# Four waits of one transformer block re-cut: gate sums, branch sums, out's first phase and the up projection's first tiles

**Trace summary.** One profiled execution on the slowest core, in us unless ns is written; L12 is line 12 of the kernel. 1 busy time (PEld: TensorE's weight loads), 2 busy tenths in 40 slices (PEclk: granted clock), 3 DMA queues, 4 the chain that ended last, 5 costly groups with the idle time before them and its releaser, 6 DMA issues.

```text
span 4114.8 us, 68265 instructions
## 1 busy us (share of the span) xinstructions
PE 3953.5 (96%) x27684; PEld 3181.8 (77%) x27684; DVE 1903.4 (46%) x4410; ACT 933.2 (23%) x2376; POOL 909.6 (22%) x754
## 2 busy tenths in 40 slices
PE   8999989989999999989989999999999999999999
PEld 3667678878885676678878887878877788888877
DVE  5666665465413666665465413232334432223343
ACT  4233321112101223321112101232322112223220
POOL 0123325434431122314434442000110000011000
PEclk9999999999999999999999999999999999999999
DMA  3111102222222111102212222211112121121122
GB/s 127 32 37 42 41 17 83 92 62 92 83 91 77 37 42 47 32 17 95 87 62 87 88 87 68 61 52 57 57 52 61 58 67 57 52 62 57 60 59 67
DMA packets 70375, 257.90 MB, mean 63 GB/s; under 512 B 7808, under 2 KB 7936, under 8 KB 69808
## 3 DMA queue, kind: packets, MB, share of 16 engines
q1 hardware_dynamic: 68160, 246.42, 19.2%
q10 hardware_dynamic: 1904, 7.11, 0.5%
HBM read 249.31 MB, written 4.19 MB: 62 GB/s over the span
## 4 chain that ended last, share of the span: by engine, by line
PE 92%; DVE 5%; issue 1%; DVEq 1%; ACT 1%; ACTq 0%; DMA 0%; PEld 0%; PEldq 0%; SPq 0%
PE ps L2393 31%; PE ps L1505 27%; PE ps L2349 9%; PE ps L1524 2%; PE ps L1608 2%; PE ps L887 2%; PE ps L1668 2%; PE ps L843 2%; PE ps L2360 1%; PE ps L1627 1%; PE ps L2408 1%; PE ps L877 1%; PE ps L2422 1%; PE ps L1029 1%; PE ps L930 1%
## 5 line engine op out<-in xcount | busy, mean ns | idle before, releaser
L1505 PE MATMUL ps<-xT,ring 128*128 128x264 f32 (+2 forms) x3392 | 782.7, 386 | 0.0
L1505 PEld LDWEIGHTS ps<-xT,ring 128*128 128x128 f32 (+1 forms) x3392 | 632.9, 190 | 111.1 <-issue 10.8
L2393 PE MATMUL ps<-arena,ring 128*128 128x256 f32 x1856 | 433.1, 381 | 10.8 <-DVE arena L2730 5.5
L2393 PEld LDWEIGHTS ps<-arena,ring 128*128 128x128 f32 x1856 | 353.4, 191 | 60.5 <-DVE arena L2730 6.3
L2349 PE MATMUL ps<-xT,ring 128*128 128x512 f32 x864 | 385.6, 601 | 7.2 <-ACT xT L2556 6.3
L2393 PE MATMUL ps<-arena 128*128 128x256 f32 x1536 | 361.6, 380 | 0.0
L2349 PEld LDWEIGHTS ps<-xT,ring 128*128 128x128 f32 x864 | 163.0, 192 | 211.0 <-issue 209.9
L1505 PE MATMUL ps<-arena,ring 128*128 128x264 f32 (+1 forms) x1408 | 318.2, 384 | 6.0 <-DVE arena L1989 3.6
L2393 PEld LDWEIGHTS ps<-arena 128*128 128x128 f32 x1536 | 292.5, 190 | 40.0
L1505 PEld LDWEIGHTS ps<-arena,ring 128*128 128x128 f32 x1408 | 264.7, 190 | 50.7 <-DVE arena L1989 5.2
L2266 POOL TENSOR_TENSOR arena<-ring 128x512 f32<-128x512 f32 (+1 forms) x120 | 142.3, 1186 | 719.5 <-DMA ring<-in_weights 596.3
(11 more groups left out here) (385 smaller groups left out, 5922.9 us busy)
## 6 DMA issues: line engine op xcount, KB each, us to landing
ring<-in_weights SPq DMA_DIRECT2D x459, 512.0 KB, 3.6
arena<-skew_dram ACTq DMA_DIRECT2D x8, 448.0 KB, 3.2
arena<-in_x SPq DMA_DIRECT2D x1, 2048.0 KB, 8.1
out_rows<-arena SPq DMA_DIRECT2D x8, 256.0 KB, 3.3
skew_dram<-arena ACTq DMA_DIRECT2D x4, 511.5 KB, 7.0
consts<-in_const SPq DMA_DIRECT2D x1, 1256.0 KB, 10.7
consts<-in_const ACTq DMA_DIRECT2D x1, 1252.0 KB, 5.9
consts<-in_const SPq DMA_DIRECT2D x1, 128.0 KB, 2.5
```

The lines of the kernel that those rows point to most:

```text
L1505: mm = pe.matmul(o[0:m, 0:cols.stop - cols.start], ws[:, k, 0:m], src[:, k, cols], start=k == 0, stop=k == nk - 1)
L2393: m = pe.matmul(bank_of(i, n), w[name][:, k, :], x[name](k), start=start and k == ks[0], stop=stop and k == ks[-1], skip_group_check=True)
```

**Timings so far.**

- runs: 4113.45 us median of 3 (4113.29, 4113.45, 4117.14)
- the profiled execution: 4116.59 us; its span, first to last instruction, 4114.8 us
- TensorE busy: 3953.5 us (96% of the span)
- VectorE, ScalarE, GpSimd busy: 46%, 23%, 22%
- first block, layer one: last group's chunk stage, gates and branches, out, up and down: 553 to 594, 594 to 818, 818 to 870, 889 to 1280 us
- the same places in layer two: from 1808, 1848, 2075, 2144 us

**Task.**

```python
p = einsum('bsd,de->bse', x, w_in)                     # u, q, k, v, zr and the gates gl
y_a, y_b, y_c = pool(u), diff_attention(q, k, v), rwkv7(zr)
branch = einsum('bsnc,ncd->bsnd', stack([y_a, y_b, y_c]), w_branch)
gates  = sigmoid(gl.reshape(b, s, 3, D_MODEL) + b_gate)
merged = sum(gates * branch, axis=2)
x   = layer_norm(alpha * x + einsum('bsd,de->bse', merged, w_out))
hid = square(relu(einsum('bsd,df->bsf', x, w_up)))
x   = layer_norm(alpha * x + einsum('bsf,fd->bsd', hid, w_down))
```

**Change tried.** Four edits, all in the first block, and a small one that they need.

1. `gate_mix(s)` moves from between `pnorm(s)` and `rowmax(s + 1)` to the end of step s, behind the output copies.
2. `y_sums(L, 1)` and `y_sums(L, 2)`, with their waits for oT and yT_c, move from behind the third gate's `combine` (n == 2) to behind the second's (n == 1). The first branches' plain products no longer wait for `ty`; product "6" does. The third branch's "1" waits for yT_c.
3. Out's first round is cut 3 + 1 k blocks instead of 2 + 2: phase one waits for merged pair 2, phase two for pair 3.
4. In the first round of up the waits are per tile: each k of "1" and "2" waits for its own tile.

`waits` is now keyed by product and k. `done` holds semaphores, and `sums_used` goes through it; a product of a single k releases nothing.

```diff
             for s in range(NCH):
                 pnorm(s)
-                if c == GROUPS - 1:
-                    gate_mix(s)
                 if s < NCH - 1:
                     rowmax(s + 1)
...
                 dve.drain()
                 if s == 3 and c < GROUPS - 1:
                     keys(dve, L, c + 1)
+                if c == GROUPS - 1:
+                    gate_mix(s)
...
             def free(i):
-                done.append(i)
+                done.append(w_free[i])
             def first(m):
                 if done:
-                    m.then_inc(w_free[done.pop(0)], 1)
+                    m.then_inc(done.pop(0), 1)
...
-                    for s in waits.get(name, []):
-                        pe.wait_ge(*s)
                     if start:
                         pe.wait_ge(*freed_before(L, i, n))
                     whole = ks[-1] == a11.shape[1] - 1
                     if name == "3" and len(slots) == 2 and whole:
                         free(slots[0][0])
                     for k in ks:
+                        for s in waits.get((name, k), []):
+                            pe.wait_ge(*s)
                         m = pe.matmul(bank_of(i, n), w[name][:, k, :], x[name](k), start=start and k == ks[0],
                                       stop=stop and k == ks[-1], skip_group_check=True)
-                        if k == ks[0]:
-                            if name == "4" and whole:
-                                m.then_inc(STEPS["sums_used"][0], 1)
-                            else:
-                                first(m)
+                        if k == ks[0] and len(ks) > 1:
+                            first(m)
+                    if name == "3" and whole:
+                        done.append(STEPS["sums_used"][0])
...
+                y_there = [[], [], [at("yT_c", L * GROUPS + GROUPS - 1)]]
...
-                        seven(L, i, i, x, range(2), True, True, {"1": [at("ty", L, n - 3)]} if jp == 0 else {})
+                        seven(L, i, i, x, range(2), True, True, {("1", 0): y_there[n - 3], ("6", 0): [at("ty", L, n - 3)]} if jp == 0 else {})
...
-                seven(L, N_MRG, N_MRG, x, range(2), True, False, {"1": [at("merged_pair", L, 1)]})
-                seven(L, N_MRG, N_MRG, x, range(2, 4), False, True, {"1": [at("merged_pair", L, 3)]})
+                seven(L, N_MRG, N_MRG, x, range(3), True, False, {("1", 0): [at("merged_pair", L, 2)]})
+                seven(L, N_MRG, N_MRG, x, range(3, 4), False, True, {("1", 3): [at("merged_pair", L, 3)]})
...
-                    waits = {"1": [normed(L * 2 + 1, j) for j in range(4)], "2": [normed(L * 2 + 1, j) for j in range(4, 8)],
-                             "5": [at("tx", L, 0)], "6": [at("tx", L, 1)], "7": [at("tx", L, 2)], "4": [at("tx", L, 3)]}
+                    waits = {("12"[j // 4], j % 4): [normed(L * 2 + 1, j)] for j in range(KD)}
+                    waits.update({(nm, 0): [at("tx", L, m)] for m, nm in enumerate("5674")})
...
-                        if jp == 0 and n == 2:
+                        if jp == 0 and n == 1:
                             took(dve, layA, a_pre(L), a_taken, f"oT@{GROUPS - 1}")
                             y_sums(L, 1)
                             dve.wait_ge(*at("yT_c", L * GROUPS + GROUPS - 1))
                             y_sums(L, 2)
```

More of the change, by code:

```diff
@@ L2331, in free @@
             def free(i):
-                done.append(i)
+                done.append(w_free[i])
             def first(m):
                 if done:
-                    m.then_inc(w_free[done.pop(0)], 1)
+                    m.then_inc(done.pop(0), 1)
             def flush():
                 while done:
-                    pe.drain().then_inc(w_free[done.pop(0)], 1)
+                    pe.drain().then_inc(done.pop(0), 1)
             def proj(tiles, name, ws, src, norm=None):
@@ L2472, in _ @@
                         x = x_blocks(lambda k, e, c: xT[:, 4 * e + k, c], lambda m, k: xm[m][:, k, :])
-                        seven(L, i, i, x, range(4), True, True, {nm: [at("xm", L, m)] for m, nm in enumerate("5674")} if i == 0 else {})
+                        seven(L, i, i, x, range(4), True, True, {(nm, 0): [at("xm", L, m)] for m, nm in enumerate("5674")} if i == 0 else {})
                     else:
@@ L2501, in _ @@
                         seven(L, i + N_UP + jp, i + N_UP + 4 * jp + s, x, range(4), s == 0, s == 3,
-                              {"1": [at("hidden", L, 4 * s + 3)]} if jp == 0 else {})
+                              {("1", 0): [at("hidden", L, 4 * s + 3)]} if jp == 0 else {})
                 flush()
```

**After the run.** Faster: a run takes 0.5% less time than it did.

The changed kernel takes 4092.98 us (median of four runs, 4090.41 to 4095.99) where the kernel before takes 4113.37 (four runs, 4110.66 to 4117.14): a ratio of 0.995, 95% interval 0.9933 to 0.9967. The forecast was 4094, its range 4085 to 4101. The profiled execution of after took 4095.99 us, span 4094.2.

What follows compares the result with a forecast made beforehand. TensorE's work is 92% of the last-ending chain, so only its standstills and half-clock stretches can move the time. Gains 4.4 + 8.7 + 7.0 + 1.4 = 21.5 us give 4095 or 4092; predicted 4094, range 4085 to 4101.

Steps and rivals of the forecast that it cites:

- term of the sum: Predicted gain of each part over two layers: 4.4, 8.7, 7.0 and 1.4 us, together 21.5.
- no wait moved to another stage: Rival for parts 2 and 3: TensorE's waits move instead of going, 4099 to 4109 us; chance 0.10.
- the 2.2 us: Chunk stage, before L1016: rowmax(1) comes earlier, so TensorE's wait shrinks by 2.2 us per layer, 4.4 in all.
- gain 0: Chunk stage behind L1016: the clock still falls behind the remaining 2.86 us wait in both layers, so it gains nothing.
- the price of now: Chunk stage: 11.43 and 9.08 us busy at half clock in layers one and two, costing 5.7 and 4.5 us.
- The rival that the clock stays up: Chunk stage: full clock behind part 1's shorter wait; 4089 us for one layer, 4084 for both; chance 0.29.
- the spare time: Third gate: the moved sums leave some 2.3 us before TensorE needs the bank at 1884.28.
- The estimate by the Trainium skill's rule: Part 2's new place: GpSimd's additions fully block VectorE, TensorE waits 0.3 us at 1884.28; the forecast kept no wait.
- the mis-sized term: Part 3, before out's second phase: waits of 2.65 and 2.67 us go, plus 1.7 of half clock in layer two: 7.0.
- fear of a clock fall behind the new wait: Up's third product: waiting for VectorE's tx sums could bring the clock down, making part 4 -1.0 us per layer.
- The offset: Whole time: 4095 from the profiled execution or 4092 from the lower pair of known times; 4094 us was predicted.
- The slower rival: Chunk stage: half clock stays to the stage's end, 21.5 us per layer, 43 in all, 4137 us; chance 0.03.

Runs made afterwards that it cites:

- the parts alone: Four kernels, each the kernel before with one of the four edits alone, in order: 4108.40, 4103.03, 4108.45 and 4114.01 us, against 4113.72 for the kernel before.
- part 1 alone: The kernel before with the first edit alone (gate_mix at the end of the step): 4108.40 us against 4113.72, ratio 0.9984.

**Why the prediction was right, point by point.**

Stage times of all the traces, mean per layer; a row compares the layers that lack a part with those that have it (left out are runs whose own edit lies in that stage):

| part | without (layers) | with (layers) | gain, two layers | term of the sum |
|---|---|---|---|---|
| 1 | 44.73 (10) | 41.34 (6) | 6.8 us | 4.4 |
| 2 | 60.61 (12) | 55.95 (12) | 9.3 | 8.7 |
| 3 | 214.55 (10) | 212.36 (14) | 4.4 | 7.0 |
| 4 | 24.41 (12) | 23.88 (14) | 1.1 | 1.4 |
| sum | | | 21.6 | 21.5 |

The whole times of the parts alone say much the same with more scatter: 5.3, 10.7, 5.3 and -0.3 us, 21.0 together. Each of these has an interval of some 3.7 us to either side. The parts add up; no wait moved to another stage. That the sum was met to 0.1 us is luck: part 1's term was 2.4 us too small and part 3's 2.6 too large.

**Part 1** had the mechanism and the 2.2 us right: idle time in the stage fell from 7.31 to 5.09 us. The step that failed is the clock's, "gain 0": the clock fell in all six layers as taken, but not at the price of now. TensorE was busy for 37.42 us in the mean without the part and 36.25 with it (32.7 to 33.1 where the clock never fell), so by these means 1.2 us a layer came from there; six layers against ten, with this scatter, show its sign better than its size. The length differs so much from layer to layer of the same code (34.32 to 37.54 us busy with the part, 36.81 to 38.11 without) that what sets it stays open. The rival that the clock stays up didn't happen behind 2.88 us. The prediction saw one GpSimd addition beside gate_mix(0), the last of its round. By the rows it was the one before, 557.84 to 559.33, that held gate_mix up, and the last waited for gate_mix. And it took the norm's length as given, where 1.84 us of the 2.88 left were GpSimd's (1.04 without it).

**Part 2** was right in all but the spare time. Counted as the prediction did, to the start of the next sum, the block took 7.55 and 8.03 us at the new place, not 6.87, and TensorE's margin was 1.6 and 1.2, not 2.3. The prediction took the old block for one that stood beside a whole round of GpSimd's additions; in layer two's rows two of the four had ended (1885.02 and 1885.90 are their starts) before it began at 1886.76. At the new place all four stood beside it, and in layer two the multiply too. No wait came of it. The estimate by the Trainium skill's rule, "SBUF — State Buffer", section "SBUF: two separate sides", had 0.3 us of wait in layer two: the sums were held up (1.22, 1.06, 1.06, 1.02 instead of 0.69 in after, layer one), but for less than four whole additions.

**Part 3** is the mis-sized term: 7.0 for a mean of 4.4. The rows that it rested on, waits of 2.65 and 2.67 us, were those of one execution in which GpSimd's round met three of the four sums in both layers. The profiled pair did give 7.36. Over the ten layers without the part the wait is 1.7 us in the mean, and the clock fell behind it in two of the ten; the one execution had it fall in one of two. The prediction took the wait's cause to be the last pair's sums and didn't ask why they took 1.3 to 1.5 us where the first of the four takes 0.43.

**Part 4** was right in the mechanism and near in size; the second tx sum is last now. The prediction's fear of a clock fall behind the new wait isn't borne out: with the part the stage varies by less than 0.1 us.

**The offset**, 4094 between 4095 and 4092, can't be told from the runs of after, which lie at 4090.4 to 4091.1 and 4094.9 to 4096.0. The slower rival, a clock that doesn't come back in the chunk stage, didn't occur in any layer.

**What to carry to other kernels.**

When VectorE is late for TensorE, look at the length of its instructions before their order: where a row is twice as long as its like, see what GpSimd does beside it. Here holding that neighbour back by one semaphore was worth more than a re-cut of the work (2.7 us of a wait against 2.2). Then ask whom the delayed work meets next. Compare stages between the same two instructions, over several traces: one profile sized a wait at 2.65 us that was 0 to 2.69 in others.

**What the runs showed of the hardware.**

VectorE's additions of two SBUF operands and GpSimd's additions take turns: in the kernel before the sums of 128x256 took 1.33 to 1.49 us beside them and 0.42 alone, and even the 128x1 multiply of the norm took 1.17 instead of 0.16. A sum with a PSUM operand is not slowed: in the same trace, beside an addition of GpSimd,

```profile
816.47 0.41 DVE L2730 TENSOR_TENSOR arena<-ps,arena 128x256 f32<-128x256 f32 x1
...
815.64 2.04 POOL L2270 TENSOR_TENSOR ring<-ring 128x512 f32<-128x512 f32 x1 [0.18 <-issue]
```

The Trainium skill, "SBUF — State Buffer", section "SBUF: two separate sides", has this as an exclusive lock that a VectorE operation with two SBUF inputs competes for; these rows agree.

A multiply by a scalar that reads one tile from SBUF and writes one there can be slowed too. L2777 takes 0.69 us alone; beside an addition of GpSimd it took 1.44 in part 1 alone and 1.64 in after:

```profile
824.07 1.64 DVE L2777 TENSOR_SCALAR xT<-xT 128x1024 f32<-128x1024 f32 x1 [4.34 <-ACT yT L2562]
...
823.90 1.27 POOL L2272 TENSOR_TENSOR arena<-ring,arena 128x512 f32<-128x512 f32 x1 [0.18 <-issue]
```

The norm's multiply L1348 kept its 0.47 us in after (0.48 alone), but it had begun at 561.33, ahead of the addition at 561.54, so it tells nothing of that.

The length of a wait alone doesn't tell whether the clock falls. Before out's second phase it fell behind 2.67 us (two layers) and stayed at 1.00 behind 2.65, 2.65 and 2.69. In the chunk stage, of matmuls 64 to 256 wide, it stayed at 1.00 behind 1.04 us (four layers) and fell behind 1.57 and 1.36 (the two layers of the run with GpSimd's sums held back to the second step); in the third gate, of matmuls 256 wide, it stayed at 1.00 behind 1.21 and 1.92.
